# Router logits from unnormalised rows, and expert 0's rows modulated after their gather, in a two-layer diffusion trunk with eight experts

## The chip, the cores and the metric

The kernel runs on one core of one Trainium2 chip. The metric is the device time of one execution in microseconds (us); the figure that counts is the median over executions. The engines are TensorE (PE; its weight loads are PEld), VectorE (DVE), ScalarE (ACT), GpSimd (POOL) and SyncE (SP, which here only issues transfers).

## The reference

256 latent tokens of width 1024 (and 256 context tokens in the first layer) pass two layers. Each layer mixes tokens (attention beside a gating group, then an output projection) and then runs a channel mixer: a dense SwiGLU in layer 0, and in layer 1 a mixture of eight experts of which each token takes two. What the change touches is the passage in layer 1 from the output projection to the first expert:

```
x_lat = x_lat + ms[2] * rmsnorm(o_lat, post_mix_g[l])          # o_lat: output projection
f_lat = modulate(rmsnorm(x_lat, pre_ffn_g[l]), ms[3], ms[4])   # h * (1 + scale) + shift
logits = (f_lat @ router_w).astype(float32)
top_v, top_i = lax.top_k(logits, 2)
top_w = softmax(top_v)
y = sum over e of gates[:, e] * swiglu(f_lat, w1[e], w3[e], w2[e])
```

The modulation factors a = pre_ffn_g * (1 + scale) and b = shift are one number per feature, the same for all 256 tokens.

## The kernel before, in words

Each engine's program is written out by hand, with semaphores between the engines; what stands first in an engine's program runs first. The tokens lie in two blocks of 128 (`tb` 0 and 1). Every large product is done in three fp32r products: a weight unit of 128x1024 is loaded into a ring of buffers (`raw`, `raw_more`; 12 buffers in the expert stage), ACT copies it to a rounded half (`w_hi`, line 1559 in the expert stage), DVE subtracts to get the rest (`w_lo`, `split_lo`, line 1656), and PE multiplies hi by hi, hi by lo and lo by hi (lines 634 to 636). A unit is loaded again when its buffer's `w_lo` is done. Rings of four units lie between the splits and PE, so the splits can be up to four units ahead. Units 0 to 3 of expert 0 can therefore be split before the expert stage begins; unit 4 is the first that has to be split while PE works.

The passage before the expert stage runs so. When the last product of the output projection is done, the second token block is squared (line 1498), rooted, scaled and added to the residual `xs` (line 1920), squared again, rooted, and scaled into `xn` (line 1795). PE turns `xn` by transposes (line 706) between dummy products (`keep_warm`, line 696). ACT and DVE apply a and b feature by feature while they empty PSUM (lines 1313 and 2276). PE multiplies by the router's weights (line 1075) and turns the result back (line 1082); it also turns the modulated rows back into `hrow` (line 1085, emptied by ACT in line 1617). `route` on DVE (lines 2115 to 2147) finds the two best experts of each token (MAX8 in line 2126), asks PE for ranks, and makes `perm`, a 0/1 matrix that picks expert 0's tokens (line 2137), then the row numbers `dest` at which POOL scatters `hrow` to DRAM for the other experts (line 615). PE gathers expert 0's rows as a product of `hrow` with `perm` (line 1102); ACT and DVE split the result into `he_hi` and `he_lo` (lines 1540 and 2173); then the first products of expert 0 begin. DVE splits units 0 to 3 in the gaps between these steps, and between unit 3 and unit 4 it runs `token_gates` (lines 2153 to 2166), which works out the gate weights.

In layer 0 and in the token mixing of layer 1, POOL runs a few elementwise operations of 128x512 beside DVE (lines 550 to 552 and 600); in the passage it runs none.

## Time and profile before

| what | value |
|---|---|
| median of 3 timed runs | 1742.45 us (1741.96 to 1743.13) |
| span of the profiled execution | 1742.3 us |
| PE busy | 1704.7 us (98%) |
| DVE busy | 1408.4 us (81%) |
| ACT busy | 1094.7 us (63%) |
| POOL busy | 80.2 us (5%) |

The span runs from the first to the last instruction of the execution that the profiler recorded. No other time of that execution is given; its span lies 0.15 us below the median of the timed runs and inside their range. Busy means that some instruction of the engine was running; a PE that is busy is not for that reason at its peak, since products are pipelined.

### The profile page before, as it was taken

The page shows a single profiled execution, that of the slowest core. Times are in us where ns is not written, and L with a number is a line of the kernel's source. Part 1 is how long each engine was busy: PE and PEld are TensorE (multiplying, and loading weights), DVE is VectorE, ACT ScalarE, POOL GpSimd, SP SyncE. Part 2 cuts the span into 40 slices and gives each one's busy share as a digit, 9 for nine tenths or more (in the row PEclk, how much of TensorE's full clock was granted, in tenths as well). Part 3 has the DMA queues.
Part 4 walks back from the last instruction along what each step waited for, and adds up shares of the span by engine and source line. Part 5 has one row for each costly group of instructions (what it writes and reads, how often), then busy time and mean ns, then how long its engine had stood idle before and what let it go on. Part 6 is the DMA issues. An engine that isn't in the chain of part 4 may idle for free.

```text
span 1742.3 us, 24357 instructions
## 1 busy us (share of the span) xinstructions
PE 1704.7 (98%) x8054; PEld 1381.5 (79%) x8054; DVE 1408.4 (81%) x1658; ACT 1094.7 (63%) x1401; POOL 80.2 (5%) x96
## 2 busy tenths in 40 slices
PE   7999999999999999999999999999999999999997
PEld 4876878888788877778888888888888888888885
DVE  4947677385664589869999999999999999999998
ACT  4435452222222354658888888888888888888886
POOL 0114000000010000410000000000000000000001
PEclk9999999999999999999999999999999999999999
DMA  9858736364575347269999999999999999999995
GB/s 346 281 167 301 266 93 201 98 185 133 154 230 158 120 127 265 86 223 372 383 360 395 388 370 394 373 375 393 364 386 387 366 396 378 372 394 370 383 378 190
DMA packets 229458, 505.28 MB, mean 290 GB/s; under 512 B 16321, under 2 KB 47169, under 8 KB 229105
## 3 DMA queue, kind: packets, MB, share of 16 engines
q1 hardware_dynamic: 225152, 492.78, 79.4%
q0 software_dynamic: 4224, 11.47, 2.3%
q8 instruction: 45, 0.74, 0.2%
q14 instruction: 37, 0.30, 0.0%
HBM read 497.34 MB, written 19.96 MB: 297 GB/s over the span
## 4 chain that ended last, share of the span: by engine, by line
PE 94%; DVE 3%; ACT 1%; issue 1%; DMA 0%; SPq 0%; DVEq 0%; ACTq 0%
PE ps L634 29%; PE ps L636 28%; PE ps L635 28%; PE ps L1160 1%; PE ps L895 1%; PE ps L933 1%; DVE w_lo L1656 1%; PE ps L921 0%; PE ps L681 0%; PE ps L661 0%; PE ps L654 0%; PE ps L1129 0%; PE ps L755 0%; PE ps L1102 0%; DMA xs<-in_x 0%
## 5 line engine op out<-in xcount | busy, mean ns | idle before, releaser
L1656 DVE TENSOR_TENSOR w_lo<-raw,w_hi 128x1024 fp32r<-128x1024 f32 x570 | 685.1, 1224 | 169.8 <-ACT w_hi L1238 142.4
L1559 ACT ACTIVATE w_hi<-raw 128x1024 fp32r<-128x1024 f32 x448 | 473.2, 1062 | 100.3 <-PE ps L636 100.3
L634 PE MATMUL ps<-w_hi,he_hi 128*128 128x512 f32 x896 | 353.7, 395 | 0.8 <-DVE w_lo L1656 0.8
L636 PE MATMUL ps<-w_hi,he_lo 128*128 128x512 f32 x896 | 349.5, 390 | 0.0
L635 PE MATMUL ps<-w_lo,he_hi 128*128 128x512 f32 x896 | 348.8, 389 | 0.0
L1656 DVE TENSOR_TENSOR w_lo<-raw_more,w_hi 128x1024 fp32r<-128x1024 f32 x224 | 273.5, 1224 | 31.1 <-ACT w_hi L1559 12.2
L1559 ACT ACTIVATE w_hi<-raw_more 128x1024 fp32r<-128x1024 f32 x224 | 237.8, 1063 | 50.9 <-PE ps L636 50.9
L1238 ACT ACTIVATE w_hi<-raw 128x1024 fp32r<-128x1024 f32 x122 | 128.4, 1059 | 196.7 <-PE ps L636 183.6
L636 PEld LDWEIGHTS ps<-w_hi,he_lo 128*128 128x128 f32 x896 | 168.1, 188 | 35.9
L634 PEld LDWEIGHTS ps<-w_hi,he_hi 128*128 128x128 f32 x896 | 168.3, 188 | 34.5 <-DVE w_lo L1656 1.2
L635 PEld LDWEIGHTS ps<-w_lo,he_hi 128*128 128x128 f32 x896 | 168.4, 188 | 33.7
L634 PE MATMUL ps<-w_hi,ae_hi 128*128 128x512 f32 x448 | 175.9, 393 | 0.0
L636 PE MATMUL ps<-w_hi,ae_lo 128*128 128x512 f32 x448 | 174.5, 390 | 0.0
L635 PE MATMUL ps<-w_lo,ae_hi 128*128 128x512 f32 x448 | 174.3, 389 | 0.0
L634 PE MATMUL ps<-w_hi,hT_hi 128*128 128x512 f32 x368 | 149.0, 405 | 3.1 <-DVE hT_lo L2053 1.5
L635 PE MATMUL ps<-w_lo,hT_hi 128*128 128x512 f32 x368 | 144.0, 391 | 0.0
L636 PE MATMUL ps<-w_hi,hT_lo 128*128 128x512 f32 x368 | 144.0, 391 | 0.0
L634 PE MATMUL ps<-hT_hi,w_hi 128*128 128x512 f32 x352 | 137.5, 391 | 1.0 <-DVE hT_lo L1819 1.0
L636 PE MATMUL ps<-hT_hi,w_lo 128*128 128x512 f32 x352 | 137.0, 389 | 0.0
L635 PE MATMUL ps<-hT_lo,w_hi 128*128 128x512 f32 x352 | 137.0, 389 | 0.0
L1673 DVE SCALAR_TENSOR_TENSOR acc<-raw,cstat,acc 128x1024 f32<-128x1024 f32 x84 | 105.2, 1279 | 1.7
L636 PEld LDWEIGHTS ps<-w_hi,ae_lo 128*128 128x128 f32 x448 | 84.1, 188 | 17.7
(273 smaller groups left out, 1971.0 us busy)
## 6 DMA issues: line engine op xcount, KB each, us to landing
raw<-in_moe_w SPq DMA_DIRECT2D x448, 512.0 KB, 6.1
raw_more<-in_moe_w SPq DMA_DIRECT2D x224, 512.0 KB, 5.8
raw<-in_ada_w SPq DMA_DIRECT2D x96, 512.0 KB, 4.4
raw<-in_ffn_w SPq DMA_DIRECT2D x66, 512.0 KB, 4.5
raw<-in_w_in SPq DMA_DIRECT2D x40, 512.0 KB, 5.6
raw<-in_w_out SPq DMA_DIRECT2D x16, 512.0 KB, 5.8
yrows<-in_x SPq DMA_DIRECT2D x9, 512.0 KB, 16.7
xe<-xrows SPq DMA_DIRECT2D x7, 512.0 KB, 6.4
```

Source lines behind the costliest of these rows:

```text
L634: pe.matmul(o, lh, rh, start=start, stop=False)
L635: pe.matmul(o, lh, rl, start=False, stop=False)
L636: return pe.matmul(o, ll, rh, start=False, stop=stop)
L895: m = pe.matmul(scores(l, t)[:, m_, :], qT[l][HD * m_:HD * m_ + HD, h, P * b:P * b + P], kT[HD * m_:HD * m_ + HD, h, k0:512], start=True, ...
L933: m = pe.matmul(ps[:, BANK_O, 0:P], wT[:, i % 2, P * kb:P * kb + P], proj[:, kb0 + kb, 2 * DA + P * h:2 * DA + P * h + P], start=(kb == 0) ...
L1160: m = pe.transpose(ps[:, 4 + s % 2, P * j:P * j + P], ae32[:, s % 2, P * j:P * j + P], ident)
L1238: act.activation(w_hi[:, u.s % SPL, :], raw_at(u.k), ACT.Copy).then_inc(hi_done, 1)
L1559: act.activation(w_hi[:, s % SPL, :], expert_raw(i), ACT.Copy).then_inc(hi_done, 1)
L1656: dve.tensor_tensor(w_lo[:, s_ % SPL, :], src, w_hi[:, s_ % SPL, :].bitcast(F32), ALU.subtract)\
L1673: ins = dve.scalar_tensor_tensor(out=total, in0=raw_at(u.k), scalar=cstat[:, k, r:r + 1], in1=total, op0=ALU.mult, op1=ALU.add)
```

## The change

The router no longer waits for normalised, modulated rows. Since logits = (x / root) @ (a * W) + b @ W, DVE scales the router's weights by a ahead of time (`rw_a`) and sums b @ W (`rw_b`) in a new `scale_router` at the end of layer 1's attention; PE turns the unnormalised residual `xs` block by block and half by half, multiplies by `rw_a`, and DVE multiplies the small logits by the reciprocal root. The gather of expert 0 reads `xn`, and a and b are applied to its 128 columns after the product (`split_first`, on ACT and DVE). The rows that go to the other experts (`hrow`) are now made by POOL from `xn`, a and b, with a and b laid out as rows in `mod_rows` by a trip through DRAM: two operations of 128x1024 for each block, after `perm` and ahead of the scatter. DVE's splits of units 0 and 1 move behind `route`, those of units 2 and 3 behind `split_first`, and `dest` moves behind these (`destinations`). The roots of the two norms now take their scale and bias on ACT, where DVE added and scaled before.

```
+        rw = place("rw", [P, KD, NE], F32, CST + 4 * C_COS)
+        rw_a = place("rw_a", [P, KD, NE], F32, CST + 4 * (C_COS + 64))
+        rw_b = place("rw_b", [P, NE], F32, CST + 4 * (C_COS + 128))
+        shifted = place("shifted", [P, NE], F32, CST + 4 * (C_COS + 136))
+        hrow = place("hrow", [P, NLAT, D], F32, Z + 16384)
+        xT = place("xT", [P, NLAT, KD, P], F32, Z + 24576)
+        mod_rows = place("mod_rows", [P, 2, D], F32, X + 8192)
...
+            link(pool.tensor_copy(mod_cols[:, 0, :], mod_a[:, 1, 1, :, 0]))
+            link(pool.tensor_copy(mod_cols[:, 1, :], mod_b[:, 1, 1, :, 0]))
+            for i in range(2):
+                pool.dma_start(mrows[i].rearrange("(p k) -> p k", p=P), mod_cols[:, i, :]).then_inc(sg("mod rows"), 16)
             gate_rows(2)
             gate_params(3)
+            pool.wait_ge(sg("rope"), 4 * NLAT)
+            pool.wait_ge(sg("mod rows"), 32)
+            pool.dma_start(rw[:, :, :], router_w[0].rearrange("(k p) e -> p k e", p=P)).then_inc(sg("mod rows"), 16)
             spatial_norms(1)
             gate_rows(3)
-            pool.wait_ge(unit_used, NS0)
-            link(pool.memset(rw[:, :, :], 0.0))
-            pool.dma_start(rw[:, :, 0:NE], router_w[0].rearrange("(k p) e -> p k e", p=P)).then_inc(sg("ws in"), 16)
+            pool.wait_ge(sg("scores"), len(items[0]) + len(items[1]))
+            pool.wait_ge(sg("mod rows"), 48)
+            for i in range(2):
+                pool.dma_start(mod_rows[:, i, :], mrows[i].partition_broadcast(P)).then_inc(sg("mod rows"), 16)
             pool.wait_ge(sg("rows filled"), 32 * NE + 16)
+            pool.wait_ge(sg("mod rows"), 80)
+            pool.wait_ge(sg("perm"), NLAT)
+            pool.wait_ge(sg("xn ffn1"), NLAT)
+            for tb in range(NLAT):
+                by_k = hrow[:, tb, :].rearrange("p (k q) -> p k q", q=P)
+                link(pool.tensor_tensor(by_k, xn[:, tb, :].rearrange("p (k q) -> p k q", q=P),
+                                        mod_rows[:, 0, :].rearrange("p (q k) -> p k q", q=P), ALU.mult))
+                pool.tensor_tensor(by_k, by_k, mod_rows[:, 1, :].rearrange("p (q k) -> p k q", q=P), ALU.add).then_inc(sg("hrow"), 1)
...
-                pe.wait_ge(sg("ws in"), 16 * 3)
-                for k in range(KD):
-                    pe.wait_ge(sg("hT32 odd ffn1" if k % 2 else "hT32 ffn1"), k // 2 + 1)
-                    q = k % 4
-                    m = pe.matmul(ps[32 * q:32 * q + 32, 0, 0:NLAT * P], rw[:, k, :], hT32_late[:, k, 0:NLAT * P], start=(k < 4), stop=(k >= 4),
-                                  tile_position=(0, 32 * q))
-                m.then_inc(sg("logits"), 1)
-                for tb in range(NLAT):
-                    if tb:
-                        pe.wait_ge(sg("logits"), 2)
-                        for half in range(NLAT):
-                            m = pe.transpose(ps[:, half, 0:P], by_expert[:, half, :], ident)
-                        m.then_inc(sg("logits"), 1)
-                    for k in range(KD):
-                        m = pe.transpose(ps[:, 4 + 2 * tb + k // 4, P * (k % 4):P * (k % 4) + P], hT32_late[:, k, P * tb:P * tb + P], ident)
-                    m.then_inc(sg("hT ps ffn1"), 1)
-                pe.wait_ge(sg("route consts"), 1)
+                pe.wait_ge(sg("rw scaled"), 1)
+                pe.matmul(ps[:, 7, 0:NE], ones, rw_b[:, :], start=True, stop=True).then_inc(sg("logits"), 1)
+                pe.wait_ge(sg("x mix1"), 2)
+                turn_x(0, 0)
+                turn_x(0, 1)
+                logits(0, range(0, 4))
+                pe.wait_ge(sg("x mix1"), 3)
+                turn_x(1, 0)
+                logits(0, range(4, 6))
+                pe.wait_ge(sg("x mix1"), 4)
+                turn_x(1, 1)
+                logits(0, range(6, KD))
+                logits(1, range(0, 4))
+                logits(1, range(4, KD))
+                pe.wait_ge(sg("z pm1"), 2 * NLAT)
                 pe.matmul(ps[:, 2, P:2 * P], ones_r[:, :], triu_r[:, :], start=True, stop=True)
+                keep_warm(6, ps[:, 7, 0:P])
...
-                pe.wait_ge(sg("hrow"), NLAT)
+                pe.wait_ge(sg("xn ffn1"), NLAT)
                 pe.wait_ge(sg("perm"), NLAT)
                 for k in range(KD):
                     for tb in range(NLAT):
-                        m = pe.matmul(ps[:, 4 + k // 4, P * (k % 4):P * (k % 4) + P], hrow[:, tb, P * k:P * k + P], perm[:, tb, :],
+                        m = pe.matmul(ps[:, 4 + k // 2, P * (k % 2):P * (k % 2) + P], xn[:, tb, P * k:P * k + P], perm[:, tb, :],
...
+            def split_first():
+                for half in range(2):
+                    act.wait_ge(sg("gathered"), half + 1)
+                    for k in (4 * half, 4 * half + 1):
+                        act.activation(he32[:, k, :], ps[:, 4 + k // 2, P * (k % 2):P * (k % 2) + P], ACT.Identity,
+                                       bias=mod_b[:, 1, 1, k, 0:1], scale=mod_a[:, 1, 1, k, 0:1]).then_inc(sg("he32 act"), 1)
+                    act.wait_ge(sg("he32 act"), 2 * half + 2)
+                    act.wait_ge(sg("he32 dve"), 2 * half + 2)
+                    act.activation(he_hi[:, 4 * half:4 * half + 4, :], he32[:, 4 * half:4 * half + 4, :], ACT.Copy).then_inc(sg("he hi"), 1)
...
-            for i in range(2):
+            norm_before_experts()
+            for i in range(AHEAD + 1):
                 split_expert_unit(i, 0, 0)
-            modulate_h("ffn1", 1, 1, NLAT, range(0, KD, 2))
-            for i in range(2, AHEAD + 1):
-                split_expert_unit(i, 0, 0)
-            for tb in range(NLAT):
-                act.wait_ge(sg("hT ps ffn1"), KD + tb + 1)
-                act.activation(hrow[:, tb, :].rearrange("p (a n) -> p a n", a=2), ps[:, 4 + 2 * tb:6 + 2 * tb, :], ACT.Copy)\
-                    .then_inc(sg("hrow"), 1)
...
+                dve.tensor_tensor(rw_a[:, :, :], rw[:, :, :], mod_a[:, 1, 1, :, 0:1].to_broadcast([P, KD, NE]), ALU.mult)
+                parts = rs[:, 0:KD * NE].rearrange("p (k e) -> p k e", e=NE)
+                link(dve.tensor_tensor(parts, rw[:, :, :], mod_b[:, 1, 1, :, 0:1].to_broadcast([P, KD, NE]), ALU.mult))
+                dve.tensor_reduce(rw_b[:, :], parts.rearrange("p k e -> p e k"), AX.X, ALU.add).then_inc(sg("rw scaled"), 1)
...
+            def norm_before_experts():
+                for tb in range(NLAT):
+                    dve.tensor_scalar(st[:, 32 + tb:33 + tb], st[:, 16 + tb:17 + tb], 1.0 / D, EPS, ALU.mult, ALU.add)\
+                        .then_inc(sg("rest"), 1)
+                for tb in range(NLAT):
+                    if tb:
+                        dve.wait_ge(sg("logits"), 1)
+                        dve.tensor_copy(shifted[:, :], ps[:, 7, 0:NE])
+                        dve.wait_ge(sg("xT ps"), 1)
+                        dve.tensor_copy(xT[:, 0, 0:4, :], ps[:, 4, :].rearrange("p (k t) -> p k t", t=P)).then_inc(sg("xT dve"), 1)
+                    dve.wait_ge(sg("ss pm1"), NLAT + tb + 1)
+                    dve.tensor_tensor(zmix[:, tb, 512:1024], ps[:, 2 * tb + 1, :], gg[:, gate_at(1, 0, 0), 512:1024], ALU.mult)\
+                        .then_inc(sg("z pm1"), 1)
+                    dve.wait_ge(sg("rt rows"), 2 * tb + 1)
+                    link(dve.reciprocal(st[:, 28 + tb:29 + tb], st[:, 24 + tb:25 + tb]))
+                    dve.wait_ge(sg("z pm1"), NLAT + tb + 1)
+                    for half in range(2):
+                        o = slice(512 * half, 512 * half + 512)
+                        dve.scalar_tensor_tensor(out=xs[:, tb, o], in0=zmix[:, tb, o], scalar=st[:, 28 + tb:29 + tb], in1=xs[:, tb, o],
+                                                 op0=ALU.mult, op1=ALU.add).then_inc(sg("x mix1"), 1)
+                    dve.wait_ge(sg("ss ffn1"), 2 * tb + 1)
+                    dve.tensor_scalar(st[:, 57 + tb:58 + tb], st[:, tb:tb + 1], 1.0 / D, EPS, ALU.mult, ALU.add).then_inc(sg("rest"), 1)
+                    if tb:
+                        dve.wait_ge(sg("xT ps"), 3)
+                        dve.tensor_copy(xT[:, 1, 0:4, :], ps[:, 0, :].rearrange("p (k t) -> p k t", t=P)).then_inc(sg("xT dve"), 1)
+                    else:
+                        scale_rows(0)
...
+                    link(dve.scalar_tensor_tensor(out=lg[:, o], in0=ps[:, (6, 3)[tb], 0:NE], scalar=st[:, 12 + tb:13 + tb], in1=shifted[:, :],
+                                                  op0=ALU.mult, op1=ALU.add))
...
+            def split_first():
+                for half in range(2):
+                    o = slice(4 * half, 4 * half + 4)
+                    dve.wait_ge(sg("gathered"), half + 1)
+                    for k in (4 * half + 2, 4 * half + 3):
+                        dve.tensor_scalar(he32[:, k, :], ps[:, 4 + k // 2, P * (k % 2):P * (k % 2) + P], mod_a[:, 1, 1, k, 0:1],
+                                          mod_b[:, 1, 1, k, 0:1], ALU.mult, ALU.add).then_inc(sg("he32 dve"), 1)
+                    dve.wait_ge(sg("he32 dve"), 2 * half + 2)
+                    dve.wait_ge(sg("he hi"), half + 1)
+                    dve.tensor_tensor(he_lo[:, o, :], he32[:, o, :], he_hi[:, o, :].bitcast(F32), ALU.subtract).then_inc(sg("he"), 1)
...
-                split_he(2 * NE * turn, 2 if turn else 4)
-                if turn == 0:
-                    split_lo(NS0 + AHEAD, expert_raw(AHEAD), NS0 + AHEAD + 1)
+                if turn:
+                    split_he(2 * NE * turn)
+                else:
+                    split_first()
+                    for i in range(2, AHEAD + 1):
+                        split_lo(NS0 + i, expert_raw(i), NS0 + i + 1)
+                    destinations()
                     token_gates()
...
+            route()
             split_lo(NS0, expert_raw(0), NS0 + 1)
-            for k in range(1, KD, 2):
-                dve.wait_ge(sg("hT ps ffn1"), k + 1)
-                dve.tensor_scalar(hT32_late[:, k, 0:NLAT * P], ps[:, hT_bank("ffn1", k), 0:NLAT * P], mod_a[:, 1, 1, k, 0:1],
-                                  mod_b[:, 1, 1, k, 0:1], ALU.mult, ALU.add).then_inc(sg("hT32 odd ffn1"), 1)
             split_lo(NS0 + 1, expert_raw(1), NS0 + 2)
-            route()
-            split_lo(NS0 + 2, expert_raw(2), NS0 + 3)
```

DVE, from `perm` to the split of unit 4, before. `w_lo<-raw_more` rows are splits of units 0 to 3, `w_lo<-raw` is unit 4 and later.

```order
L2137 TENSOR_SCALAR perm<-ps,rs 128x128 x2
L2139 TENSOR_TENSOR rs<-ps,rs 128x16
L2141 TENSOR_TENSOR rs<-rs 128x32
L2143 TENSOR_REDUCE rs<-rs 128x4
L2144 CAST dest<-rs 128x4
L2146 TENSOR_REDUCE rs<-ps 128x1
L2147 CAST flag<-rs 128x1
L1656 TENSOR_TENSOR w_lo<-raw_more,w_hi 128x1024
L2173 TENSOR_TENSOR he_lo<-ps,he_hi 128x512 x2
L1656 TENSOR_TENSOR w_lo<-raw_more,w_hi 128x1024
L2153 TENSOR_TENSOR rs<-ps,mask_r 128x2
```

The same place in the changed kernel, where `split_lo` is line 1713 and `he_120` is the new `he32`.

```order
L2241 TENSOR_SCALAR perm<-ps,rs 128x128 x2
L1713 TENSOR_TENSOR w_lo<-raw_more,w_hi 128x1024 x2
L2280 TENSOR_SCALAR he_120<-ps,mod_a,mod_b 128x128 x2
L2284 TENSOR_TENSOR he_lo<-he_120,he_hi 128x512
L2280 TENSOR_SCALAR he_120<-ps,mod_a,mod_b 128x128 x2
L2284 TENSOR_TENSOR he_lo<-he_120,he_hi 128x512
L1713 TENSOR_TENSOR w_lo<-raw_more,w_hi 128x1024 x2
L2246 TENSOR_TENSOR rs<-ps,rs 128x16
L2247 TENSOR_TENSOR rs<-rs 128x32
```

All four splits now stand behind `perm`, where two stood before, and `he_lo` reads two tiles of SBUF where one of its inputs was PSUM (`ps`).

POOL, from the second gate row to the scatter, before.

```order
L570 DMA grows<-arow 16x1x32 x4
L576 DMA gg<-grows 128x512 x2
L608 MEMSET rw 128x256
L609 DMA rw<-in_router_w 128x8x8
L615 DMA xrows<-hrow,dest 2048x1024 x4
```

The same place in the changed kernel; the load of `rw` has moved ahead, to the middle of the attention.

```order
L579 DMA grows<-arow 16x1x32 x4
L585 DMA gg<-grows 128x512 x2
L626 DMA mod_rows<-mrows 128x1024 x2
L633 TENSOR_TENSOR hrow<-xn,mod_rows 128x1024
L635 TENSOR_TENSOR hrow<-hrow,mod_rows 128x1024
L633 TENSOR_TENSOR hrow<-xn,mod_rows 128x1024
L635 TENSOR_TENSOR hrow<-hrow,mod_rows 128x1024
L640 DMA xrows<-hrow,dest 2048x1024 x4
```

Four operations of 128x1024 with two SBUF inputs are added to POOL, between `perm` and the scatter.

## Rows read from the trace of the kernel before

**Rows 1.** The page: span; busy time, share and instructions of PE.

```profile
span 1742.3 us, 24357 instructions
PE 1704.7 (98%) x8054; PEld 1381.5 (79%) x8054; DVE 1408.4 (81%) x1658; ACT 1094.7 (63%) x1401; POOL 80.2 (5%) x96
```

**Rows 2.** Windows, expert stage: length, then busy us of PE, PEld, DVE, ACT, POOL; PEclk, DMA.

```profile
790.00:890.00 100.00, 100.00 (x455) 82.71 (x454) 93.53 (x87) 80.61 (x84) 0.00 (x0) 1.00 1.02 380
1600.00:1720.00 120.00, 120.00 (x548) 99.38 (x547) 111.62 (x103) 97.86 (x103) 4.63 (x4) 1.00 0.97 359
```

**Rows 3.** Waits from 786 us to the end: us in total, times, longest.

```profile
PE ps L634 <- DVE w_lo L1656: 0.8, 1, 0.8
```

**Rows 4.** Timeline of PE: first product of expert 0; its unit 4.

```profile
779.30 0.48 PE L634 MATMUL ps<-w_hi,he_hi 128*128 128x512 f32 x1
...
785.77 0.50 PE L634 MATMUL ps<-w_hi,he_hi 128*128 128x512 f32 x1 [0.75 <-DVE w_lo L1656]
```

**Rows 5.** Timeline of DVE from `perm` to unit 4: start, us.

```profile
771.48 0.17 DVE L2126 MAX8 rs<-rs 128x8 f32<-128x8 f32 x1
...
773.35 0.61 DVE L2137 TENSOR_SCALAR perm<-ps,rs 128x128 f32<-128x128 f32 x2
...
774.98 1.23 DVE L1656 TENSOR_TENSOR w_lo<-raw_more,w_hi 128x1024 fp32r<-128x1024 f32 x1
...
780.21 0.69 DVE L2173 TENSOR_TENSOR he_lo<-ps,he_hi 128x512 fp32r<-128x512 f32 x1 [1.61 <-ACT he_hi L1540]
780.81 1.22 DVE L1656 TENSOR_TENSOR w_lo<-raw_more,w_hi 128x1024 fp32r<-128x1024 f32 x1
781.95 0.15 DVE L2153 TENSOR_TENSOR rs<-ps,mask_r 128x2 f32<-128x2 f32 x1
...
784.48 8.07 DVE L1656 TENSOR_TENSOR w_lo<-raw,w_hi 128x1024 fp32r<-128x1024 f32 x7
```

**Rows 6.** Timeline, second token block after the output projection.

```profile
759.23 0.60 ACT L1498 ACTIVATE ptmp<-ps 128x512 f32<-128x512 f32 x1 [0.70 <-PE ps L636]
...
761.00 1.28 DVE L1920 SCALAR_TENSOR_TENSOR xs<-zmix,st,xs 128x1024 f32<-128x1024 f32 x1
```

**Rows 7.** Timeline of PE: eight transposes, twelve dummy products (two passes each).

```profile
762.39 1.04 PE L706 MATMUL ps<-cst,xn 128*128 128x128 f32 x8
763.27 2.84 PE L696 MATMUL ps<-cst 128*128 128x128 f32 x24
```

**Rows 8.** Tile `arow`: a DVE copy from PSUM; ns min/median/max, first and last start.

```profile
L1757 DVE COPY arow<-ps x8: 684/692/692, 17.1 to 147.9; 128x512 f32<-128x512 f32 x8
```

**Rows 9.** Timeline of DVE near the end of layer 1's attention.

```profile
727.61 0.34 DVE L2015 TENSOR_SCALAR proj<-ps,att 128x128 f32<-128x128 f32 x1
729.51 0.35 DVE L2015 TENSOR_SCALAR proj<-ps,att 128x128 f32<-128x128 f32 x1 [1.56 <-PE ps L933]
```

**Rows 10.** Timeline of POOL, end of layer 0's mixer.

```profile
604.67 2.99 POOL L600 TENSOR_TENSOR y<-y,gg 128x512 f32<-128x512 f32 x2 [108.84 <-ACT sgf L1321]
...
630.09 1.44 POOL L600 TENSOR_TENSOR y<-y,gg 128x512 f32<-128x512 f32 x1 [6.50 <-ACT sgf L1321]
```

**Rows 11.** Timeline of DVE in the same stretch.

```profile
604.10 2.41 DVE L1829 TENSOR_TENSOR y<-y,gg 128x512 f32<-128x512 f32 x2
606.44 2.31 DVE L1656 TENSOR_TENSOR w_lo<-raw,w_hi 128x1024 fp32r<-128x1024 f32 x1
...
629.17 1.22 DVE L1656 TENSOR_TENSOR w_lo<-raw,w_hi 128x1024 fp32r<-128x1024 f32 x1
```

**Rows 12.** Groups of POOL's instructions: busy us, mean ns of one.

```profile
L550 POOL TENSOR_SCALAR proj<-proj,st 128x512 f32<-128x512 f32 x6 | 13.8, 2292 | 48.2 <-DVE st L2006 48.2
```

**Rows 13.** Windows of half a us: length, PE busy, PEclk, DMA share, GB/s.

```profile
774.50:775.00 0.50, 0.50 (x6) 0.78 0.00 0
775.00:775.50 0.50, 0.50 (x4) 0.50 0.12 33
...
778.00:778.50 0.50, 0.50 (x6) 0.80 0.36 45
```

More of the change, by code:

```diff
@@ L237, in program @@
         xs = place("xs", [P, NB, D], F32)
+        CST = end[0]
         cst = place("cst", [P, C_END], F32)
@@ L241, in program @@
         mod_b = place("mod_b", [P, 2, 2, KD, 2], F32)
+        mod_cols = place("mod_cols", [P, 2, KD], F32)
         sub_bc = place("sub_bc", [P, P], F32)
@@ new lines, in logits @@
+            def logits(tb, ks):
+                for k in ks:
+                    if k == 0:
+                        pe.wait_ge(sg("xT dve"), tb + 1)
+                    if k == 4:
+                        pe.wait_ge(sg("xT act"), tb + 1)
+                    m = pe.matmul(ps[:, (6, 3)[tb], 0:NE], xT[:, tb, k, :], rw_a[:, k, :], start=(k == 0), stop=(k == KD - 1))
+                if ks[-1] == KD - 1:
+                    m.then_inc(sg("logits"), 1)
+            def route():
+                pe.wait_ge(sg("rw scaled"), 1)
[13 more added lines that the diff above has]
+                pe.wait_ge(sg("z pm1"), 2 * NLAT)
@@ L1303, in modulate_first @@
                         split_upto(first + k // 2 + 1)
-            def modulate_h(key, l, which, nb, ks):
-                for k in ks:
-                    if k == 0:
-                        act.wait_ge(sg("ada fin"), len(ADA_SEQ))
-                        act.wait_ge(sg("mod fin"), len(MODS))
-                    act.wait_ge(sg("hT ps " + key), k + 1)
-                    for r in range(nb // 2):
-                        ins = act.activation(hT32(key)[:, k, 256 * r:256 * r + 256], ps[:, hT_bank(key, k), 256 * r:256 * r + 256], ACT.Identity,
-                                             bias=mod_b[:, l, which, k, r:r + 1], scale=mod_a[:, l, which, k, r:r + 1])
-                    ins.then_inc(sg("hT32 " + key), 1)
             def post_square(key, half, b, n, src, junk_):
@@ L1632, in final_root @@
                 act.wait_ge(sg("ms pf1"), tb + 1)
-                act.activation(st[:, 24 + tb:25 + tb], st[:, 20 + tb:21 + tb], ACT.Sqrt).then_inc(sg("rt pf1"), 1)
+                act.activation(st[:, 24 + tb:25 + tb], st[:, 20 + tb:21 + tb], ACT.Sqrt).then_inc(sg("rt rows"), 1)
             squares(0)
@@ L2034, in attend @@
                         split_upto(at["out", l, 0][0].s)
+                    if l and t == n - 1:
+                        scale_router()
                     if l == 0 and t == NORM_AT[l] + 1:
@@ L2110, in route, with scale_rows @@
+            def scale_rows(tb):
+                dve.wait_ge(sg("rt rows"), 2 * tb + 2)
+                link(dve.reciprocal(st[:, 12 + tb:13 + tb], st[:, 8 + tb:9 + tb]))
+                dve.wait_ge(sg("x mix1"), 2 * tb + 2)
+                dve.tensor_scalar(xn[:, tb, :], xs[:, tb, :], st[:, 12 + tb:13 + tb], None, ALU.mult).then_inc(sg("xn ffn1"), 1)
             def route():
@@ L2166, in token_gates, with split_he @@
                 link(dve.tensor_tensor(others, rs[:, 86:90], part, ALU.subtract))
-            def split_he(n, bank=2):
+            def split_first():
+                for half in range(2):
+                    o = slice(4 * half, 4 * half + 4)
[6 more added lines that the diff above has]
+                    dve.tensor_tensor(he_lo[:, o, :], he32[:, o, :], he_hi[:, o, :].bitcast(F32), ALU.subtract).then_inc(sg("he"), 1)
+            def split_he(n):
                 for half in range(2):
@@ L2172, in split_he @@
                     he = he_hi[:, 4 * half:4 * half + 4, :].bitcast(F32)
[L2173 removed]
+                    dve.tensor_tensor(he_lo[:, 4 * half:4 * half + 4, :], ps[:, 2 + half, :].rearrange("p (k t) -> p k t", t=P), he,
                                       ALU.subtract).then_inc(sg("he"), 1)
```

137 lines of the change are left out of this document (81 added, 56 removed).

## The prediction

> **What bounds the kernel now.** The page first: PE is busy for 1704.7 of 1742.3 us [rows 1]. Busy says little where products are pipelined, so the windows of the expert stage come next: PE is busy in all 100 us from 790 and all 120 us from 1600, at full clock, DVE in 93.5 of the 100 [rows 2], and the list of waits has PE waiting for a split for only 0.8 us after 786 us [rows 3]. From there the end is set by PE alone: whatever moves the start of the steady stage moves the end by as much. That start is unit 4 of expert 0. The timeline shows PE beginning expert 0 at 779.30, then standing still for the split of unit 4, and going on at 785.77 without a further hole [rows 4]. The reader is to see that 779.30 is not the time that counts: DVE is late, not PE. DVE's row for unit 4 starts at 784.48, behind unit 3 (780.81) and the gate weights (781.95 on) [rows 5]. So I follow DVE from the output projection to its split of unit 4, and take the difference to 784.48.
>
> **The front of the passage.** The last product ends just before ACT's square at 759.23, and the residual is done at 761.00 + 1.28 = 762.28 [rows 6]. After the change DVE first copies four turned tiles of block 0. They are turned only after the last product: four transposes of 1.04 / 8 = 0.13 us [rows 7] and some 0.25 us to land, so 760.0; a copy of 0.69 [rows 8]; the gate product, another 128x512 (0.69); a reciprocal with its wait, 0.25; two halves of 0.64 (half of 1.28). The residual ends at about 762.9, 0.6 later than before. Behind it PE has four transposes (0.5) and ten logit products not yet done. Each is two passes; a pass of the dummy products takes 2.84 / 24 = 0.118 [rows 7], so 2.4 us. With waits the logits are there at 766.4 to 766.6. DVE scales them (0.2) and starts block 1's maximum at about 766.8. Before, that row is at 771.48 and `perm` ends at 773.35 + 0.61 = 773.96, 2.5 later [rows 5]. The steps between are the same, so `perm` ends at about 769.25: **4.7 us earlier**. This is what the change gives, and it gives it to PE's gather, since PE's turned rows, the modulation and `hrow` are gone from between.
>
> **The part on DVE.** From the end of `perm` to the start of unit 4 DVE took 784.48 - 773.96 = 10.5 us, of which 1.02 for `dest` and the flag (773.96 to 774.98), 2.5 for the gate weights (781.95 to 784.48), two splits and two `he_lo`, and the rest waits for the gather [rows 5]. Now all four splits of units 0 to 3 stand there (1.15 each in a row: 8.07 / 7), two pairs of small PSUM operations, two `he_lo` (0.6), then `dest` and the gate weights. Without any new wait but those for ACT's rounding (two times some 0.7 us), this is 4.6 + 1.2 + 1.2 + 1.4 + 1.0 + 2.5 = 11.9, less 0.2 of overlap with the copies: unit 4 at 769.25 + 11.7 = 781.0 to 781.3, **3.2 to 3.5 us earlier** than 784.48.
>
> **The part on POOL.** Its four new operations read SBUF twice each, as `w_lo` and the new `he_lo` do. The trace has this pair at the end of layer 0's mixer. Two POOL operations of 128x512 run from 604.67 to 607.66, and the split that DVE starts at 606.44 takes 2.31 in place of 1.22, ending 1.1 after POOL does; the two gate products ahead of it take 2.41 together [rows 10, 11]. Later the split at 629.17 ends at 630.39, and POOL's operation, begun at 630.09, ends at 631.53 [rows 10, 11]. So the two exclude each other for a whole instruction, in turn, and an operation of 128x512 holds its turn for 1.14 (630.39 to 631.53). At 128x1024 I take 2.3.
>
> POOL starts when `perm` is done, with DVE already in the split of unit 0. In turn: unit 0 to 770.4; POOL to 772.7; unit 1 to 773.8; POOL to 776.1; `he_lo` to 776.7; POOL to 779.0; `he_lo` to 779.6; POOL to 781.9; units 2 and 3 to 784.2; `dest` to 785.2; gate weights to 787.8. The small PSUM operations and ACT's rounding lie beside POOL's turns. Unit 4 starts at 787.8, against 784.48: **3.3 us later**. Of 4 x 2.3 = 9.2 us of POOL, 6.7 come on top of DVE's path.
>
> The GPSIMD Engine Reference of the Trainium skill (section 2.1, Instruction dispatch) puts two-input work on POOL at about 2.5 cycles of 1.2 GHz an element, by which 1024 elements are an estimated 2.1 us; the four would then cost 0.8 less and unit 4 would be 2.5 late. Rows 10 give 1.14 for 512, from which the 2.3 is doubled. What no row shows is POOL reading with a stride, as it now reads `mod_rows`: the bounds are 1.14 (no growth with size) and 2 x 2.29 = 4.6, from its slowest operation of 128x512 [rows 12]; I stay at 2.3, the same kind of operation. At 1.14 the sum is 3.3 - 4.6 = -1.3, limited by the case without POOL; at 4.6 for all four it is +12.5.
>
> **The clock.** Before, PE was nearly idle from 771.6 to 774.1 and its granted clock fell to half from 774.7 to 778.3 [rows 13]; a spell costs some 1.7 us of PE at full speed (six slices of half a us at half speed, and the two at the edges). That one lay inside the gather, ahead of DVE's waits, and cost nothing at the end. Now PE waits for `he_lo` to 776.7, for unit 2 from 779.5 to 783.1 and for unit 4 from 785.8 to 789.1, over three us each time. A spell that runs on past 789.1 is paid in full: bounds 0 and 1.7, and I take 1.1, two thirds of a spell, since PE stands idle here at least as long as it did there.
>
> **What costs nothing.** `scale_router` is six small operations, some 1.2 us by the rows of that kind; DVE waits 1.56 for PE where they stand [rows 9]. If that cover is short, up to 0.3 us is added to the attention. POOL's loads of `rw` and `mod_rows` lie in its idle time, 30 us or more ahead of their use, but the scatter now starts after `dest`, at about 786 in place of 775.6, beside the ring's refill; other rows wait for it only 50 us later.
>
> **Sum.** +3.3 for DVE and POOL, +1.1 for the clock: 4.4 us, from the profile's span of 1742.3, which is 0.15 below the median of 1742.45; on the median, **1746.8**.
>
> **Rivals.**
> 1. The clock holds, or comes back before 789.1: +3.3 or a little less, 1745.5. Against it stand three idle gaps, for it that each is broken by 2.7 us of products.
> 2. POOL doesn't hold DVE up here, because it finds its turn only between DVE's instructions, or its operations are done in DVE's waits for the gather. Then the 3.2 us of the part on DVE are kept, less the same clock spell (3.3 us of idle ahead of unit 4): 1742.45 - 2.2 = 1740.3, not slower. It decides from a POOL turn of under about 1.5 us (3.3 - 4 x 0.8 = 0). The split of 2.31 us [rows 11] speaks against it. In SBUF — State Buffer of the Trainium skill (SBUF: two separate sides) whichever of the two starts first holds the shared port for its whole instruction; by that rule, this rival falls, and the trace's 2.31 agrees.
> 3. The strided read makes POOL's two operations on each block slower, 3.5 us in the mean: +3.3 + 4.8 + 1 = 1751.5. No row shows it; the range of rows 12 leaves room.
> 4. The transposes of `xs` and the logits come later than worked out, by a us or two, since each of their steps waits on three engines: the sum shifts by as much, to 1748.
>
> **How the numbers follow.** The forecast with rival 4 around it has 0.55, rival 1 0.17, rival 2 0.15, rival 3 0.13. About 0.2% (3.5 us) is what a measurement of this kernel can tell from no change, so the bounds are 1739.0 and 1745.9. Slower: three quarters of the forecast, a third of rival 1, all of rival 3, 0.58. Same: the rest of the forecast, of rival 1 and some two thirds of rival 2, 0.34. Faster: the remainder of rival 2, 0.08, if the clock holds as well. The range runs from 1740.5, inside rival 2, to 1751.5, at rival 3, which leaves out under 0.1 on either side.
>
> **What would show it.** In the profile after: `perm` done near 769 (step one); four POOL rows of 2.3 us or more between 769 and 783, with splits of units 1 and 2 of over 3 us beside them; PE's unit 4 at 789 with the wait put on a split; a stretch of half clock behind 785. I am wrong if the splits beside POOL's rows keep 1.2 us, if POOL's rows are not near 2.3, or if the expert stage behind unit 4 gets holes of its own, since its ring is refilled while the scatter runs.

## The result, and the profile after

The change makes the kernel slower. In the first comparison the median is 1753.64 us (1750.93 to 1754.17, 5 runs) against 1743.13 before, a ratio of 1.0052 with an interval of 1.0041 to 1.0063 (the two medians by themselves give 1.0060); in a second one, on another occasion, it is 1751.06 against 1743.90, 1.0037 (1.0023 to 1.0050). The forecast was 1746.8, and 1751.5 the end of its range, so the first median lies outside and the second just inside. The profiled execution, the shortest of the five, took 1750.93 us and lies inside the range; its span is 1749.1, 6.8 above the span of before.

The page after:

```profile
span 1749.1 us, 24338 instructions
...
PE 1706.6 (98%) x8030; PEld 1383.9 (79%) x8030; DVE 1417.2 (81%) x1663; ACT 1094.7 (63%) x1405; POOL 97.9 (6%) x105
```

The expert stage is as it was [rows 2]; windows of it after the change (columns as there):

```profile
1600.00:1720.00 120.00, 120.00 (x548) 99.40 (x547) 111.28 (x102) 98.28 (x105) 0.00 (x0) 1.00 1.01 376
```

From unit 4's first product to the end of the span it is 956.17 us, before 956.53 [rows 1, 4]. So the whole loss lies ahead of unit 4. PE's timeline there answers to [rows 4, 7] (start, length, line, operation, tiles; in brackets the idle time before it and what ended it):

```profile
764.10 3.11 PE L1097 MATMUL ps<-rw_a,xT 128*128 128x8 f32 x20
...
767.32 2.87 PE L721 MATMUL ps<-cst 128*128 128x128 f32 x12
769.84 0.35 PE L1121 MATMUL ps<-mask_r,ones_r 128*128 128x8 f32 x1
...
771.61 5.72 PE L1133 MATMUL ps<-perm,xn 128*128 128x128 f32 x32 [0.56 <-DVE perm L2241]
779.79 0.47 PE L659 MATMUL ps<-w_hi,he_hi 128*128 128x512 f32 x1 [2.46 <-DVE he_lo L2284]
...
787.00 0.80 PE L659 MATMUL ps<-w_hi,he_hi 128*128 128x512 f32 x1 [4.21 <-DVE w_lo L1713]
...
792.93 0.50 PE L659 MATMUL ps<-w_hi,he_hi 128*128 128x512 f32 x1 [0.44 <-DVE w_lo L1713]
```

Unit 4 is at 792.93 instead of 785.77. Twelve dummy passes take 2.87 us, 0.24 each, where [rows 7] have 0.118: half clock. DVE's timeline answers to [rows 5]:

```profile
767.51 0.17 DVE L2230 MAX8 rs<-rs 128x8 f32<-128x8 f32 x1
...
770.66 0.16 DVE L2239 TENSOR_TENSOR rs<-ps,mask_r 128x2 f32<-128x2 f32 x1 [1.99 <-PE ps L1123]
770.85 0.61 DVE L2241 TENSOR_SCALAR perm<-ps,rs 128x128 f32<-128x128 f32 x2
771.38 5.01 DVE L1713 TENSOR_TENSOR w_lo<-raw_more,w_hi 128x1024 fp32r<-128x1024 f32 x2
...
777.86 1.79 DVE L2284 TENSOR_TENSOR he_lo<-he,he_hi 128x512 fp32r<-128x512 f32 x1 [0.83 <-ACT he_hi L1595]
...
781.12 2.03 DVE L2284 TENSOR_TENSOR he_lo<-he,he_hi 128x512 fp32r<-128x512 f32 x1 [0.83 <-ACT he_hi L1595]
783.08 5.01 DVE L1713 TENSOR_TENSOR w_lo<-raw_more,w_hi 128x1024 fp32r<-128x1024 f32 x2
...
791.65 2.36 DVE L1713 TENSOR_TENSOR w_lo<-raw,w_hi 128x1024 fp32r<-128x1024 f32 x2
```

The reader is to see two things: the wait of 1.99 us for the ranks ahead of `perm`, and pairs of splits of 5.01 us, which alone would take about 2.4. Beside them stands POOL:

```profile
771.70 3.61 POOL L633 TENSOR_TENSOR hrow<-xn,mod_rows 128x1024 f32<-128x1024 f32 x1 [39.58 <-DVE perm L2241]
775.39 3.71 POOL L635 TENSOR_TENSOR hrow<-hrow,mod_rows 128x1024 f32<-128x1024 f32 x1
779.06 3.54 POOL L633 TENSOR_TENSOR hrow<-xn,mod_rows 128x1024 f32<-128x1024 f32 x1
782.68 3.19 POOL L635 TENSOR_TENSOR hrow<-hrow,mod_rows 128x1024 f32<-128x1024 f32 x1
```

A row of POOL includes its own wait. The first begins at 771.70, while DVE's split of 771.38 (1.22 us if undisturbed) runs to about 772.6; from there to POOL's end at 775.31 is 2.7, and DVE's next split has to wait for it. This stretch, in which DVE can't begin, is called POOL's **turn**.

And the granted clock (seventh figure, after the five engines) in windows of a microsecond: it falls at about 765.4, while the logits products run, and stays at half until 775.6.

```profile
764.00:765.00 1.00, 1.00 (x12) 1.00 (x11) 0.57 (x3) 0.83 (x5) 0.00 (x0) 1.00 0.00 0
765.00:766.00 1.00, 1.00 (x8) 1.00 (x8) 0.90 (x5) 1.00 (x3) 0.00 (x0) 0.69 0.00 0
766.00:767.00 1.00, 1.00 (x6) 1.00 (x7) 0.34 (x1) 1.00 (x3) 0.00 (x0) 0.50 0.00 0
```

Three lengths, with the time ahead of the square and the 1.3 us from DVE's split of unit 4 to PE's product, add up to the span, and every run below is read by them: the **front**, from ACT's square of block 1 to the end of `perm`; the **passage**, from there to DVE's split of unit 4; and the **rest**, from PE's first product of unit 4.

| kernel | front | passage | rest | ratio to before |
|---|---|---|---|---|
| before | 14.73 | 10.52 | 956.5 | 1 |
| after, first | 11.50 | 20.19 | 956.2 | 1.0052 |
| after, again | 12.14 | 20.01 | 956.2 | 1.0037 |
| no POOL operations | 13.66 | 13.86 | 956.5 | 1.0014 |
| rows in order | 13.77 | 17.95 | 957.9 | 1.0037 |
| no dummies | 9.68 | 20.18 | 956.3 | 1.0030 |
| dummies at waits | 10.15 | 20.19 | 956.2 | 1.0030 |
| wide logits | 9.27 | 20.14 | 956.5 | 1.0032 |
| POOL spread | 10.69 | 12.48 | 963.8 | 1.0046 |
| POOL on before | 14.74 | 15.58 | 956.5 | 1.0040 |
| mended | 9.80 | 17.13 | 956.6 | 1.0022 |
| mended, no POOL | 9.79 | 14.82 | 958.1 | 1.0003 |
| rows on DVE | 9.79 | 14.12 | 956.5 | 1.0001 |
| rows on DVE, warm | 9.79 | 14.11 | 957.1 | 1.0006 |

The lengths are those of one execution each; the ratios are those of 5 to 11 runs, with intervals about 0.001 to either side.

### The profile page after: what moved, and what is told of

It is laid out like the page before. It is cut to its first block, busy times and chain, and to the rows that moved or that the text cites. A ratio compares the mean times of both kernels' runs of the same rounds, so it can differ in the third digit from the quotient of the medians.

```text
span 1749.1 us, 24338 instructions
## 1 busy us (share of the span) xinstructions
PE 1706.6 (98%) x8030; PEld 1383.9 (79%) x8030; DVE 1417.2 (81%) x1663; ACT 1094.7 (63%) x1405; POOL 97.9 (6%) x105
## 4 chain that ended last, share of the span: by engine, by line
PE 92%; DVE 4%; ACT 1%; issue 1%; DMA 1%; SPq 0%; DVEq 0%; ACTq 0%
PE ps L659 29%; PE ps L661 28%; PE ps L660 28%; PE ps L1191 1%; PE ps L908 1%; DVE w_lo L1713 1%; PE ps L946 1%; DMA raw<-in_ada_w 1%; PE ps L934 0%; PE ps L706 0%; PE ps L686 0%; PE ps L768 0%; PE ps L1160 0%; PE ps L679 0%; DMA xs<-in_x 0%
## 5 line engine op out<-in xcount | busy, mean ns | idle before, releaser
L1713 DVE TENSOR_TENSOR w_lo<-raw_more,w_hi 128x1024 fp32r<-128x1024 f32 x224 | 278.7, 1248 | 30.9 <-ACT w_hi L1620 12.2
```

The lines of the kernel that those rows point to most:

```text
L1713: dve.tensor_tensor(w_lo[:, s_ % SPL, :], src, w_hi[:, s_ % SPL, :].bitcast(F32), ALU.subtract)\
```

## The experiments

**What POOL costs.** First its four operations were taken out.

```
-  for tb in range(NLAT):
-      pool: hrow = xn * a ; hrow = hrow + b
...
-  scatter hrow
+  scatter xn
```

> Left out: POOL's four products and sums over 128x1024 between `perm` and the scatter; the rows of experts 1 to 7 are scattered without their scale and shift. Theory (the four POOL operations hold DVE up for 2.7 us each on the way to unit 4): the DVE chain from `perm` to the split of unit 4 shrinks by most of 4 x 2.7 = 10.8 us, as far as it isn't then bound by the gather: unit 4's first product 6 to 9 us earlier than in the changed kernel (at 784 to 787 instead of 792.9), the time 6 to 9 us under the changed kernel's (1743 to 1747). Rival (the loss sits in the clock and in the ranks, the POOL turns are hidden): the time within 2 us of the changed kernel's, 1749 to 1755.

Measured: 1747.11 us, ratio 1.0014 (1.0005 to 1.0024), at the upper edge of what the theory named and below the rival's 1749. The passage is 6.3 us shorter, 13.86 instead of 20.19. Unit 4 nevertheless began only at 790.17, outside what the theory said, since this execution's clock fell at 764 and its front took 13.66. The splits are back at their own length:

```profile
774.96 2.35 DVE L1707 TENSOR_TENSOR w_lo<-raw_more,w_hi 128x1024 fp32r<-128x1024 f32 x2
778.63 0.73 DVE L2274 TENSOR_SCALAR he<-ps,mod_a,mod_b 128x128 f32<-128x128 f32 x2 [1.33 <-PE ps L1127]
780.20 0.69 DVE L2278 TENSOR_TENSOR he_lo<-he,he_hi 128x512 fp32r<-128x512 f32 x1 [0.84 <-ACT he_hi L1589]
```

Against these rows each of the four DVE stretches after the change was held up once: 5.01 - 2.35 = 2.66, 1.79 - 0.69 = 1.10, 2.03 - 0.69 = 1.34, and 2.66 again, together 7.76. A little of that comes back as DVE's wait of 1.33 for a gather at half clock.

Then the order of the rows was changed, so that POOL reads without a step:

```
-  mod_rows[:, 0, :].rearrange("p (q k) -> p k q", q=P)
+  mod_rows[:, 0, :].rearrange("p (k q) -> p k q", q=P)
```

> The POOL operations read their scale and shift rows in the order in which they lie (the a and b of other features are applied to experts 1 to 7). Theory (the step of 8 floats between elements of `mod_rows` is what makes DVE's waits 2.7 instead of the 2.3 of the old POOL products): each POOL turn 0.4 shorter, unit 4 about 1.6 us earlier, time 1749 to 1752. Rival (the order makes no difference, 2.7 is what a 128x1024 product with a row operand holds): turns stay at 2.6 to 2.8 and the time within 0.7 us of the changed kernel's.

```profile
774.35 4.50 DVE L1713 TENSOR_TENSOR w_lo<-raw_more,w_hi 128x1024 fp32r<-128x1024 f32 x2
...
780.32 1.29 DVE L2284 TENSOR_TENSOR he_lo<-he,he_hi 128x512 fp32r<-128x512 f32 x1 [0.83 <-ACT he_hi L1595]
...
783.08 1.31 DVE L2284 TENSOR_TENSOR he_lo<-he,he_hi 128x512 fp32r<-128x512 f32 x1 [0.83 <-ACT he_hi L1595]
```

A POOL turn is 4.50 - 2.35 = 2.15 us instead of 2.66, and the passage 2.24 shorter: the theory holds, by more than it said. The median, 1751.88, doesn't show it; the profiled execution was the longest of the five (1753.41), with a front of 13.77 and a rest 1.4 us longer than before the change. The GPSIMD Engine Reference of the Trainium skill (section 7, Performance pitfalls for Q7 kernels) says that a read of SBUF whose step is over 8 bytes costs half as much again per element. Here one of two inputs has a step of 32 bytes and the turn grows by 0.51 of 2.15, 24%: the direction agrees, the size is smaller.

The same cost on the kernel before, with nothing else of the change:

```
+  pool.wait_ge(sg("perm"), NLAT)
+  for _ in range(4):
+      pool: spare0 = spare0 * spare1      # spare1 read with the step of 8
   pool.wait_ge(sg("hrow"), NLAT)
```

> The kernel before, with four POOL products of 128x1024 on spare memory behind `perm`, one operand read with the step of 8; nothing waits for their results but the scatter. Theory (POOL's turns cost DVE's passage 6.3 us whatever else the change does): `perm` to unit 4 18 to 19 us instead of 12.4, the time 5 to 6.5 us over the kernel before. Rival (they only cost in the changed kernel, where DVE has the split of `he` in two steps): time within 2 us of the kernel before.

Measured: 1750.13 us against 1743.47, ratio 1.0040 (1.0026 to 1.0054); the passage is 5.06 us longer (from `perm` to unit 4 on PE 17.5, where 18 to 19 was expected), the front is unchanged. So POOL's four operations alone, on the old kernel, cost nearly as much as the change. (The gather of this execution ran at full clock and took 3.81 us; before it ran at half [rows 13] and took 5.44. DVE's two waits of 1.6 to 1.7 us for it are gone, so the 5.06 is what is left after the turns have filled them.) Its DVE rows show more than splits being held:

```profile
775.26 2.50 DVE L2151 CAST dest<-rs 128x4 uint32<-128x4 f32 x1
...
778.05 3.68 DVE L1663 TENSOR_TENSOR w_lo<-raw_more,w_hi 128x1024 fp32r<-128x1024 f32 x1
781.66 1.28 DVE L2180 TENSOR_TENSOR he_lo<-ps,he_hi 128x512 fp32r<-128x512 f32 x2
782.86 2.78 DVE L1663 TENSOR_TENSOR w_lo<-raw_more,w_hi 128x1024 fp32r<-128x1024 f32 x1
...
786.27 2.29 DVE L2164 TENSOR_SCALAR rs<-rs 128x2 f32<-128x2 f32 x1
```

A cast of four numbers takes 2.50 us instead of 0.17, while two `he_lo` that read PSUM keep their 0.69 beside POOL. SBUF — State Buffer of the Trainium skill (SBUF: two separate sides) names, as what takes the port shared with POOL, DVE's operations with two SBUF inputs or in a mode that uses two ports. The spared `he_lo`, with one input in PSUM, agrees; the cast has a single input, and that it ran in such a mode no run shows.

**Can the cost be hidden?** POOL's four operations were spread over expert 0.

```
+  pool.wait_ge(unit_used, NS0 + 6 + 24 * tb)      # ahead of the product
+  pool.wait_ge(unit_used, NS0 + 18 + 24 * tb)     # ahead of the sum
```

> POOL's four operations wait for expert 0's units 6, 18, 30 and 42, so that one of them falls into every 17 us of unit products instead of all into the passage; the second expert's rows are fetched at the 60th unit instead of the 40th. Theory (what the four operations cost is DVE's waiting on the way to unit 4, and a single turn of 2.7 us later is covered by the splits that are ahead): `perm` to unit 4's first product as without POOL's operations, 15.7 us instead of 22.1, the time 5 to 6.5 us under the changed kernel's in the same state of the clock. Rival (DVE is busy 93% in the unit stage and can't make up a turn of 2.7 us): TensorE waits for `w_lo` 1.5 to 2.7 us after each of the four, and the time is within 1.5 us of the changed kernel's.

```profile
784.84 0.50 PE L661 MATMUL ps<-w_hi,he_hi 128*128 128x512 f32 x1 [2.91 <-DVE w_lo L1715]
...
792.25 0.50 PE L661 MATMUL ps<-w_hi,he_hi 128*128 128x512 f32 x1 [1.43 <-DVE w_lo L1715]
...
812.20 0.50 PE L661 MATMUL ps<-w_hi,he_hi 128*128 128x512 f32 x1 [1.23 <-DVE w_lo L1715]
...
830.51 0.50 PE L661 MATMUL ps<-w_hi,he_hi 128*128 128x512 f32 x1 [1.23 <-DVE w_lo L1715]
```

and its list of waits from 790 to 960 us (total, times, longest):

```profile
PE ps L661 <- DVE w_lo L1715: 5.3, 5, 1.4
```

Unit 4 now starts at 784.84, ahead of the kernel before, and it is all given back: PE waits for a split after POOL operations, and the rest is 963.8 instead of 956.5, 5.3 of it in the listed waits. Ratio 1.0046 (1.0032 to 1.0060), no better than the change. The rival is right: an engine busy 93% has no room for a turn of POOL. The passage of 12.48 is also the cleanest measure of the DVE part alone, since its gather ran at full clock (3.81 us).

**The clock in the front.** Three edits of PE's order.

```
-  keep_warm(6, ps[:, 7, 0:P])         # ahead of the wait for the mask
```

> The twelve dummy products ahead of the ranks are left out. Theory (they run at half clock, end 1.3 us after the mask and so hold the ranks up): ranks start with the mask, 1.2 us earlier, `perm` and unit 4 1.2 us earlier, the time about 1 us less. Rival (they keep the clock from falling further; without them half clock lasts longer and takes the gain back): time the same within 0.5 us or up to 3 us longer, the spell of 0.50 beyond 776.

```profile
768.15 0.38 PE L1120 MATMUL ps<-mask_r,ones_r 128*128 128x8 f32 x1 [1.13 <-DVE mask_r L2234]
```

Measured: 1748.98, ratio 1.0030 (1.0021 to 1.0040). The ranks now start with the mask, and the front is 9.68 instead of 11.50: at half clock the dummies had themselves been what DVE waited for. The theory holds for the front, with a gain of 1.8 for the 1.2 expected, as the clock also fell later, at 766.2. The time alone doesn't settle it: the change itself had 1.0052 and 1.0037.

```
   turn_x(0, 0); turn_x(0, 1)
+  keep_warm(2)
   logits(0, range(0, 4))
+  keep_warm(2)
   pe.wait_ge(sg("x mix1"), 3)
```

> Two dummy products each put where TensorE waited 0.35 and 0.40 us among the row transposes (at 761 and 762.4). Theory (these idle times are what the granted clock answers with 0.50 from 765.6 to 775.3): the clock stays at 1.00 there, the ranks start 1.2 us earlier and the gather takes 3 instead of 5.7 us; unit 4 1.5 to 3 us earlier, time 1 to 3 us less. Rival (the fall comes from something else, such as the narrow 8-column products): clock again 0.50 from about 766, time the same or 0.2 us longer.

Measured: 1749.89, ratio 1.0030 (1.0018 to 1.0042). The clock still fell, at 766.5, and the gather took 5.44 us: the theory that these two waits bring the fall is refuted. The fall came 7 us after the first router product instead of 5.6, and the front is 1.35 shorter; whether the dummies put the fall off isn't shown, since its moment differs from one execution to the next (below).

```
   # dummies left out, and
-  matmul(ps[.., 0:NE], xT[:, tb, k, :], rw_a[:, k, :])
+  matmul(ps[.., 0:64], xT[:, tb, k, :], rw_a[:, k:k + KD, :])
```

> The dummies ahead of the ranks left out as in the run without them, and each logits product streams 64 columns of the router's weights instead of 8 (56 results aren't read). Theory (the narrow products, 8 columns each, are what the clock answers with 0.50 from 766 on): clock 1.00 up to the ranks and into the gather, logits products no longer than before (0.13 us a record, set by the load of their 128x128 operand), `perm` to the first expert product 2 to 3 us shorter than the 8.9 us of the run without dummies, time 1 to 3 us under that run's (1746 to 1748). Rival (the clock falls by something else, the wait of 0.35 to 0.40 us among them): edges of the spell as in the run without dummies (766 to 773.5), time the same within 0.7 us, or longer if 64 columns cost more than 8.

```profile
765.01 2.34 PE L1097 MATMUL ps<-rw_a,xT 128*128 128x64 f32 x20
```

And the windows of this run (columns as above; the ranks start at 768.80):

```profile
766.00:767.00 1.00, 1.00 (x12) 1.00 (x10) 0.90 (x5) 1.00 (x2) 0.00 (x0) 1.00 0.00 0
767.00:768.00 1.00, 0.47 (x5) 0.33 (x3) 0.83 (x5) 1.00 (x2) 0.00 (x0) 1.00 0.00 0
768.00:769.00 1.00, 0.20 (x2) 0.20 (x2) 0.71 (x5) 1.00 (x2) 0.00 (x0) 1.00 0.00 0
```

Twenty passes take 2.34 us with 64 columns, as fast as full clock allows with 8 (2.33 in the run with POOL spread), and the clock stays at 1.00 until 770.8, through the ranks. The front is 9.27, the shortest. So with the wider products the fall is gone from the front of this run, as the theory said (in the four kernels below that have them too it came at 767.9 to 778.5, in two of them shortly ahead of the end of `perm`); but its gain is not there: 1749.88, ratio 1.0032 (1.0021 to 1.0043). From the start of `perm` to the first expert product both runs take 8.94 us, because DVE and POOL set that pace, not the gather.

**The change again**, for the two groups of times in its first five runs (1751 and 1754).

> The changed kernel itself, beside the two others on one chip. Theory (two lengths of the front of the passage, by when the clock falls: 11.1 us from the first router product to `perm` where it falls at 765.3, 13.3 where it falls at 764): times in two groups about 2.2 us apart, ratio to the kernel before 1.0045 to 1.006. Rival (the groups have another cause): the profile's own front and its group don't go together.

Measured: four runs at 1750.8 to 1751.4 and one at 1748.95, none at 1754; the profiled one, at 1751.38, has a front of 12.14 and the fall at 764.6. Ratio 1.0037, below what was expected. That the front's length follows the moment of the fall is seen in the five profiles whose front has the same program: 13.8 and 13.7 with the fall 3.1 and 3.3 us after the first router product, 12.1 at 4.9, 11.5 at 5.6, 10.7 at 6.5. That the first comparison's three runs at 1754 were of the first kind is likely, and their granted clock, averaged over the execution, agrees (0.991 to 0.992, where the two at 1751 have 0.993 and 0.994); but no trace of them shows it.

**A mended version.** Rows in feature order through DRAM, no dummies, wide logits, and the split of unit 0 moved into DVE's wait for the ranks.

> The changed kernel with four edits: scale and shift rows written to HBM in feature order, so that POOL reads them as they lie; no dummies ahead of the ranks; logits products with 64 columns; DVE splits unit 0 while it waits for the ranks instead of behind `perm`. Theory (each shortens its own piece of the passage: rows in order 2.2 us from `perm` to unit 4, the split 1.15 less what `perm` is late by it, dummies and narrow products 2.2 ahead of `perm`): first router product to `perm` 8.9 to 9.4 us, `perm` to unit 4 about 18.7 to 19, the time 4 to 5.5 us under the changed kernel's, ratio to the kernel before 1.000 to 1.002. Rival (the gains aren't additive, since DVE waits for the half-clock gather once POOL lets it go): `perm` to unit 4 above 20 and ratio 1.003.

Measured: 1746.56, ratio 1.0022 (1.0012 to 1.0031). From the start of `perm` to PE's unit 4 it is 19.0, as expected; the ratio is just above the stretch named. Without POOL's operations, the same kernel:

> The same with POOL's four products and sums left out (rows of experts 1 to 7 unscaled and unshifted). Theory (without POOL's turns the rewrite is a gain): `perm` to unit 4 about 14.6 us, unit 4 0.5 to 2 us earlier than in the kernel before, ratio 0.9985 to 1.000. Rival (other parts of the change cost as much as POOL): ratio 1.001 or more, as in the run that took only the POOL operations out.

Measured: 1744.07, ratio 1.0003 (0.9994 to 1.0012), between theory and rival. The passage was 14.82, not the 12.7 that the 14.6 implied, since the gather ran at half clock throughout (6.54 us), DVE stood still for it 2.81 us, and the next spell of half clock lay behind unit 4 (rest 958.1). So even a change without POOL's price is no gain: the front's 4.9 us go into a passage 4.3 longer.

Then the four operations were given to DVE, in its waits:

```
   split_lo(NS0 + 1, ...)
+  dve: hrow0 = xn0 * a ; hrow1 = xn1 * a
...
   dve: he32 (two columns of this half)
+  dve: hrow[half] = hrow[half] + b
   wait for ACT's he_hi
```

> The mended kernel with the four products and sums taken off POOL and given to DVE, where it waits in the mended run without POOL's operations: two behind the split of unit 1 (2.81 us of waiting for the gather stand there), one each behind the two pairs of `he` (0.84 and 0.52 + 0.84). Theory (DVE needs 1.15 to 1.2 us for what takes a turn of 2.3 to 2.8 from it on POOL, and most of it falls into its waits): from the end of `perm` to the split of unit 4 15.3 to 16.3 us, against 17.1 with POOL and 14.8 without the work; ratio to the kernel before 1.000 to 1.0012. Rival (what POOL did is simply added to DVE's path, 4.7 us): 19.5 us, ratio 1.0025 or more.

```profile
770.47 1.22 DVE L2394 TENSOR_TENSOR hrow<-xn,mod_rows 128x1024 f32<-128x1024 f32 x1
771.60 1.22 DVE L2395 TENSOR_TENSOR hrow<-xn,mod_rows 128x1024 f32<-128x1024 f32 x1
772.86 0.73 DVE L2274 TENSOR_SCALAR he<-ps,mod_a,mod_b 128x128 f32<-128x128 f32 x2
773.50 1.22 DVE L2276 TENSOR_TENSOR hrow<-hrow,mod_rows 128x1024 f32<-128x1024 f32 x1
774.64 0.69 DVE L2279 TENSOR_TENSOR he_lo<-he,he_hi 128x512 fp32r<-128x512 f32 x1
```

Measured: 1743.89 against 1744.44, ratio 1.0001 (0.9992 to 1.0010). The full computation, and the same time as the kernel before: DVE has no wait left from 767.5 to unit 4, and the four operations, 4.5 us of work, cost nothing that the runs can tell. The passage of 14.12 is shorter than the theory allowed (15.3). Last, dummies in PE's waits for the mask and for `perm`:

```
+  keep_warm(5)
   pe.wait_ge(sg("mask"), 1)
...
+  keep_warm(4)
   pe.wait_ge(sg("perm"), NLAT)
```

> The same, with five dummy products where TensorE waits 1.33 us for the mask and four where it waits 1.0 to 1.3 us for `perm`. Theory (the clock falls at 767.5 to 768 in answer to these two waits, and the gather then takes 6.3 to 6.5 us at 0.50): the clock stays at 1.00 until the gather is done, the gather takes 3 to 4 us, the split of unit 4 is 0.5 to 1.5 us earlier than without the dummies, ratio 0.9990 to 1.0005. Rival (the narrow rank products or something ahead of the waits bring the fall): edge again between 767 and 770, gather over 5 us, time within 0.5 us of the run without the dummies or a little longer.

```profile
771.26 3.84 PE L1127 MATMUL ps<-perm,xn 128*128 128x128 f32 x32 [0.20 <-DVE perm L2237]
777.26 0.47 PE L652 MATMUL ps<-w_hi,he_hi 128*128 128x512 f32 x1 [2.16 <-DVE he_lo L2281]
```

In this execution the theory of the clock holds, the gather takes 3.84 instead of 5.44 and the clock falls only at 778.5; and it gains nothing: passage 14.11 against 14.12, ratio 1.0006 (0.9997 to 1.0015). DVE had no wait left that a faster gather could shorten. So what the four operations fill on DVE are waits for a gather at half clock. With the gather at full clock they aren't free: the run with POOL spread, whose passage holds none of them and one split more, took 12.48. No version beat the kernel before.

## Why the prediction was wrong

The direction and the mechanism held, two terms of the passage were mis-sized, and the step that failed is the front: it put what the clock costs there at nothing, without a reason. In the profiled execution, against the forecast's span of 1746.7 (both columns add up with 1.3 us from split to product; 12.48 is from the run with POOL spread, 7.71 what is left of 20.19):

| term | forecast | measured |
|---|---|---|
| start of the square | 759.23 | 759.96 |
| front | 10.0 | 11.50 |
| passage: DVE alone | 11.85 | 12.48 |
| passage: POOL on top | 6.7 | 7.71 |
| unit 4 to the end, with the clock's 1.1 | 957.6 | 956.2 |

**The start of the square** (+0.7) isn't the change's. DVE's gate product at 615.93 in layer 0's mixer, ahead of which both programs have the same instructions, starts at 616.48 after the change; from there to the square it is 143.30 us before and 143.48 after, 143.35 to 143.48 over all changed kernels. Why executions differ ahead of it was not looked for.

**The front of the passage** is the step that failed most. Block 1's maximum came at 767.51, 7.55 us behind the square where 7.57 was forecast, but by luck: where the logits ran at full clock it came 6.8 behind, and the fall at 765.4 took up the difference. From there the prediction took the ranks as following the mask at once, as before, 2.5 us from the maximum to the end of `perm`; it took 3.95. What it left out is that the clock could fall in the front: it priced a fall only behind unit 4. Half clock slowed the dummies ahead of the ranks and the ranks, DVE waited 1.99 us for them, and `perm` ended at 771.46 instead of 769.25, 1.5 late beside the 0.7. With those dummies gone the front is 9.7, and with wide logits 9.3, so at full clock 10.0 was if anything too long. In other executions of the same front it took 13.7, 3.7 over the forecast; if the runs at 1754 were of that kind, it is also why the first median left the range, which the profiled execution by itself does not.

**The part on DVE** was forecast at 11.85 and measures 12.48 where neither POOL nor the clock disturbs it. That this alone would make unit 4 3.2 us earlier isn't what the chip gives: with half clock in the gather the passage is 13.9, and in the mended kernel, whose front is 9.8, leaving POOL out gave 1.0003.

**The part on POOL** was right in mechanism: DVE and POOL in turn, a whole instruction at a time, shown in the changed kernel and on the kernel before. "The same kind of operation" at 2.3 was the error: read in order the turn is 2.15 and costs 5.5 (17.95 - 12.48), read with the step it is 2.66 and costs 7.7 (6.3 beside the run without POOL's operations, whose gather ran at half clock). Rival 3 had named the stride, at 3.5 for a turn that measured 2.66. Rival 2 fell.

**The clock** behind unit 4 cost nothing in the profiled execution, because its spell from 785.9 to 792.7 lay beside the products of units 2 and 3, behind which PE still waited 0.44 us for the split of unit 4; in two other kernels a spell lay behind unit 4, and the rest is 1.4 and 1.6 longer. Rival 4 named the effect in the front, steps that come later than worked out, with another cause.

**What costs nothing**, `scale_router` and the loads, cost 0.2 us at the most, by the lengths given with the square: behind `scale_router` DVE still waits 0.72 us for PE.

## What to carry to other kernels

Ask of work moved to POOL what it takes from DVE, not whether POOL is idle. Four products of 128x1024 cost 5 to 8 us there, wherever they were put, and on DVE, in waits that it had anyway, nothing that could be measured. Where DVE is busy 93%, spreading such work over the stage returns the cost in small waits.

A chain that is shortened ahead of a packed engine gains only what that engine can take up: here 5 us less of front came with 4 us more of passage. And dummy products are work in TensorE's queue: at half clock those meant to fill a wait outlast it.
